# A quarter of peer_v's columns of the second token tile from gathered rows on VectorE

## Chip, cores and metric

The kernel runs on one core of a Trainium2 chip. Its time is the device time of one execution in microseconds; lower is better. Engine names in the profile: PE is TensorE (matmuls), PEld its weight loads, DVE is VectorE, ACT is ScalarE, POOL is GpSimd, SP is SyncE, which issues most DMAs.

## What is computed

One layer of a decoder over 288 tokens: 256 of a prompt, in two token tiles of 128, and 32 sample tokens. The change lies in the PEER feed-forward layer. It picks 16 experts for each of 8 heads, so 128 for a token, and adds up their rows of `V` (16384 rows of 2048 float32 numbers), each with its own weight:

```python
idx = e1 * PEER_KEYS + e2                  # (tokens, 8 heads, 16)
g = jax.nn.softmax(vs, axis=-1)
def block(args):
    xb, ib, gb = args
    ub = jnp.take(U, ib, axis=0)
    act = jax.nn.gelu(jnp.einsum('thkd,td->thk', ub, xb).astype(f32)) * gb
    vb = jnp.take(V, ib, axis=0)
    return jnp.einsum('thk,thkd->td', act.astype(V.dtype), vb).astype(c.dtype)
```

## The kernel before

The stages run one behind another: the mixer, the PEER queries and top-k, the products with `U`, the sum over `V` (here called peer_v), and the tail with its gate and norm. The products with `U` gather rows by index, one gather of 128 rows of 8 KB for each of a token tile's 128 experts, and VectorE takes the dot products.

The sum over `V` for the 256 prompt tokens reads all of `V` instead. GpSimd, VectorE, ScalarE and TensorE first spread the weights out into `dense`, which holds for each expert e1, e2 and each prompt token the weight or zero, with e1 on the partitions. Then a loop runs over the 128 values b of e2; this text calls a pass a tile. In tile b SP loads the 128 rows of `V` whose e2 is b (1 MB, into `natural[b % 2]`, in the buffer called ring), and TensorE multiplies them by `dense[:, b, :]` and adds into the eight PSUM banks `ps[4 * i + 2 * hf + c]`: i is the token tile, hf the half of 1024 columns and c its quarter of 512.

Each float32 product is made of three matmuls of rounded numbers. ScalarE casts the weights to `act_h` and each half of the rows to `vh` (v_high); VectorE takes the rests, `act_l` and `vl` (v_low). The matmuls are vh by act_h, vh by act_l and vl by act_h: for a half, two token tiles and two quarters, 12, and 24 for a tile.

What sets the order: each engine's instructions run in program order and wait on counting semaphores. TensorE starts half hf of tile b when `vh` is there, and half 0 also only when `act_l` is (`al_done`). ScalarE may write `vh` of a half when TensorE is done with that half of the tile before (`v_done`), and SP loads tile b + 2 when VectorE has made both halves of `vl` of tile b (`vl_done`). VectorE's loop is in `dve_peer`: act_l (L1458), the two halves of vl (L1462), and then, in some tiles, work for the sample tokens.

The 32 sample tokens spread over 128 partitions, four to a token, with 32 experts each. Their rows are gathered by POOL (L1115) into two buffers `srow`. After every odd tile up to 63 `sample_dot` (L1444) takes a dot product with a gathered row of `U`; after each of the tiles 74 to 105 `sample_add` (L1452 for the first, then L1454) adds a weighted row of `V` into `acc`. POOL gathers the next row when VectorE is done with the buffer. `o.settle()` makes VectorE wait for the ends of its own earlier instructions.

At the end ScalarE and VectorE copy the PSUM banks of token tile 0 and 1 into `otok`, and TensorE turns them.

Of the kernel before, what the change touches and what calls it, by code (L numbers as in the profile page):

```python
# [29 lines left out]
P = 128  # L30
# [77 lines left out]
def build(nc, ins, outs):  # L108
    ctx = ExitStack()
    with ctx:  # L110
# [944 lines left out]
        vh = alias("v_high", ring_at + 16384, 2, 1024)  # L1055
        vl = alias("v_low", ring_at + 16384 + 8192, 2, 1024)
        otok = wk(19700, 2, D)
        COLS = [slice(0, P), slice(P, 2 * P), slice(2 * P, NI)]

        def sp_peer(sp):  # L1060

            sp.wait_ge(sem("q_used"), 4 * KD)
            sp.dma_start(keyn, ins["peer_keys"][0].rearrange("h c k d -> k (h c) d")).then_inc(sem("key_in"), 16)

            for s in range(2):
                sp.wait_ge(sem("dot_done"), NG - NG % NR + s - (NR if NG % NR <= s else 0) + 1)
                sp.dma_start(natural[s], v_v[:, s, :]).then_inc(sem(f"v_in{s}"), 16)
            with sp.Fori(1, PK // 2) as i:
                for s in range(2):
                    sp.wait_ge(sem("vl_done"), i * 4 + (2 * s - 2))  # L1070
                    sp.dma_start(natural[s], v_v[:, ds(i * 2 + s, 1), :].rearrange("a b d -> a (b d)")).then_inc(
                        sem(f"v_in{s}"), 16)

        def pool_peer(pool):

            def gather(n):
                pool.wait_ge(sem("idx_ready"), n // 32 + 1)
                if n >= NR:
                    pool.wait_ge(sem("dot_done"), n - NR + 1)
                pool.indirect_dma_start(rows[n % NR], None, u_rows,  # L1080
                                        bass.IndirectOffsetOnAxis(ap=idx[:, n:n + 1], axis=0)).then_inc(
                    sem(f"g_in{n % NR}"), 16)

            def onehots(g, js):
                s, t = g % 2, 4 * g
                if g >= 2:
                    pool.wait_ge(sem("g_done"), g - 1)
                for j in js:
                    m = pool.tensor_scalar(ohA[s][:, j, :], iota[:], ex3[:, 0, t + j:t + j + 1], ex3[:, 2, t + j:t + j + 1],  # L1089
                                           ALU.is_equal, ALU.mult)  # L1090
# [18 lines left out]
            for half, (table, done) in enumerate(((u_rows, "s_dot"), (v_rows, "s_added"))):  # L1109
                for j in range(NS_):  # L1110
                    if j >= 2:
                        pool.wait_ge(sem(done), j - 1)
                    elif half:
                        pool.wait_ge(sem("s_dot"), NS_ - 1 + j)
                    pool.indirect_dma_start(srow[j % 2], None, table,  # L1115
                                            bass.IndirectOffsetOnAxis(ap=idx[:, NG + j:NG + j + 1], axis=0)).then_inc(
                        sem(f"s_in{j % 2}"), 16)

        def pe_peer(pe):
            pe.wait_ge(sem("key_in"), 16)  # L1120
# [68 lines left out]
            def tile(b, slot, first, last):  # L1189
                for hf in range(2):  # L1190
                    pe.wait_ge(sem("vh_done"), b * 2 + (hf + 1))
                    if hf == 0:
                        pe.wait_ge(sem("al_done"), b + 1)
                    for i in range(2):
                        a_h, a_l = (a[:, slot, i * P:(i + 1) * P] for a in (act_h, act_l))
                        for a in (a_h, a_l):
                            for c in range(2):
                                pe.matmul(ps[4 * i + 2 * hf + c], a, vh[:, hf, 512 * c:512 * c + 512],  # L1198
                                          start=first and a is a_h, stop=False)
                    pe.wait_ge(sem("vl_done"), b * 2 + (hf + 1))  # L1200
                    for i in range(2):
                        for c in range(2):
                            m = pe.matmul(ps[4 * i + 2 * hf + c], act_h[:, slot, i * P:(i + 1) * P],  # L1203
                                          vl[:, hf, 512 * c:512 * c + 512], start=False, stop=last)
                    m.then_inc(sem("v_done"), 1)
# [6 lines left out]
            tile(PK - 2, 0, False, False)  # L1212
            tile(PK - 1, 1, False, True)

            pe.wait_ge(sem("s_added"), NS_)
            for k in range(KD):
                c = k // 4
                pe.wait_ge(sem("o_copied0"), c + 1)
# [8 lines left out]
        def act_peer(act, o):  # L1227
# [29 lines left out]

            def softmax_exp(i, groups):
                act.wait_ge(sem("idx_ready"), groups)
                o.do(act.activation(gt[:, COLS[i]], gt[:, COLS[i]], ACT.Exp), sem("vexp_ready"))  # L1260

            def values(i):
                act.wait_ge(sem("dot_done"), P * (i + 1))
                o.do(act.activation(val[:, COLS[i]], val[:, COLS[i]], ACT.Gelu_apprx_tanh), sem("gelu_done"))
# [42 lines left out]
            gates_high(0)  # L1307
            for b in range(PK):
                if b == 70:
                    act.wait_ge(sem("s_dot"), NS_)  # L1310
                    o.do(act.activation(val[:, COLS[2]], val[:, COLS[2]], ACT.Gelu_apprx_tanh), sem("gelu_done"))
                act.wait_ge(sem(f"v_in{b % 2}"), 16 * (b // 2 + 1))
# [10 lines left out]
        def dve_peer(v, o):  # L1323
# [60 lines left out]
            def softmax(i):  # L1384
# [4 lines left out]
                v.wait_ge(sem("vexp_ready"), i + 1)  # L1389
# [4 lines left out]
                o.do(v.tensor_tensor(g, g, bc(gsum[:, 1, at], TK), ALU.mult))  # L1394

            def gated(i):
                v.wait_ge(sem("gelu_done"), i + 1)
# [44 lines left out]
            def sample_dot(j):  # L1442
                v.wait_ge(sem(f"s_in{j % 2}"), 16 * (j // 2 + 1))
                o.do(v.tensor_tensor_reduce(srow[j % 2], srow[j % 2], cS, 1.0, 0.0, ALU.mult, ALU.add,  # L1444
                                            val[:, NG + j:NG + j + 1]), sem("s_dot"))

            def sample_add(j):
                v.wait_ge(sem(f"s_in{j % 2}"), 16 * (NS_ // 2 + j // 2 + 1))
                a = val[:, NG + j:NG + j + 1]
                o.settle()  # L1450
                if j == 0:
                    o.do(v.tensor_scalar(acc, srow[0], a, None, ALU.mult), sem("s_added"))  # L1452
                else:
                    o.do(v.scalar_tensor_tensor(acc, srow[j % 2], a, acc, ALU.mult, ALU.add), sem("s_added"))  # L1454

            for b in range(PK):
                v.wait_ge(sem("ah_done"), b + 1)
# [12 lines left out]
            v.wait_ge(sem("v_done"), 2 * PK)  # L1470
            for c in range(4):
# [133 lines left out]
        def _(sp):  # L1605
            for i, (t0, n) in enumerate(TOK):
                src = ins["x_prompt"][0, t0:t0 + n, :] if i < 2 else ins["x_sample"].rearrange("b s d -> (b s) d")
                sp.dma_start(xin[0:n, i, :], src).then_inc(sem(f"x_in{i}"), 16)
# [355 lines left out]
```

## Time and profile before

| | us |
|---|---|
| Median of 3 runs | 2604.55 (2595.22 to 2608.69) |
| The profiled execution | 2601.44 |
| Its span, first to last instruction | 2599.7 |
| Peer_v stage in it | 1694.9 to 2428.0 |
| TensorE busy in the span | 1747.0 (67%) |
| VectorE busy | 1905.9 (73%) |
| ScalarE busy | 666.5 (26%) |
| POOL busy | 474.4 (18%) |

The shares are means over stages with different limits, so they say little about one stage; the views by stretch of time, by line, and in order of time do. Idle time in brackets of a timeline row stands ahead of the instruction and names what ended it.

### The profile page before, as it was taken

The numbers are of one execution on the slowest core, as the hardware profiler recorded it, in microseconds if no ns is written. First come the engines' busy times: TensorE is split into PE (matmuls) and PEld (weight loads), VectorE is DVE, ScalarE is ACT, GpSimd is POOL, SyncE is SP. The second block draws the span as 40 slices with busy tenths as digits, with TensorE's granted clock in tenths as the row PEclk, the third lists the DMA queues.
The fourth block names the chain that finished last, engine by engine and source line by source line (L and its number), as shares of the span: only waits on it lengthen the run. The fifth ranks groups of instructions, "written<-read, shape, count | busy, mean of one in ns | idle before, by whom it ended". The sixth has DMA issues, their size and how long they took to land. (4 is left out here: it accounts for less than half of the span.)

```text
span 2599.7 us, 24892 instructions
## 1 busy us (share of the span) xinstructions
PE 1747.0 (67%) x8393; PEld 1426.5 (55%) x8393; DVE 1905.9 (73%) x2892; ACT 666.5 (26%) x1092; POOL 474.4 (18%) x530
## 2 busy tenths in 40 slices
PE   7899992689997600000000331699999999999897
PEld 6677772466797600000000331577888877778697
DVE  3269889546666699999999878666666668865566
ACT  2210000321234300000001442244444444444443
POOL 0000000000000123333324996810000011100000
PEclk9879996777898755555555555899999999999998
DMA  6214440133454579999988999077777769965453
GB/s 162 91 41 145 137 129 32 59 109 117 128 161 118 190 265 345 371 375 422 409 323 309 374 373 395 36 257 276 286 277 277 261 254 355 357 239 182 132 143 104
DMA packets 228628, 585.92 MB, mean 225 GB/s; under 512 B 24340, under 2 KB 170388, under 8 KB 170388
## 3 DMA queue, kind: packets, MB, share of 16 engines
q0 software_dynamic: 46080, 335.56, 34.0%
q1 hardware_dynamic: 182484, 249.61, 29.5%
q8 instruction: 27, 0.44, 0.1%
q14 instruction: 37, 0.30, 0.0%
HBM read 573.01 MB, written 12.13 MB: 225 GB/s over the span
## 5 line engine op out<-in xcount | busy, mean ns | idle before, releaser
L1335 DVE CUSTOM_DVE_ANT_0 ring<-ring,ps 128x2048 f32<-128x2048 f32 x205 | 466.4, 2280 | 40.6 <-DMA ring<-in_peer_u,work 39.7
L1462 DVE TENSOR_TENSOR v_low<-ring,v_high 128x1024 fp32r<-128x1024 f32 x256 | 315.0, 1231 | 225.0 <-ACT v_high L1316 224.8
L1080 POOL DMA_INDIRECT ring<-in_peer_u,work x205 | 197.2, 962 | 1192.8 <-DVE work L1381 876.5
L1316 ACT CAST v_high<-ring 128x1024 fp32r<-128x1024 f32 x256 | 268.2, 1048 | 266.3 <-DMA ring<-in_peer_v 147.4
L1198 PE MATMUL ps<-v_high,act_h 128*128 128x512 f32 x1024 | 325.6, 399 | 10.0 <-ACT v_high L1316 9.2
L1198 PE MATMUL ps<-v_high,act_l 128*128 128x512 f32 x1024 | 322.9, 396 | 0.0
L261 PE MATMUL ps<-low,ring 128*128 128x288 f32 x1280 | 315.6, 410 | 6.5 <-DVE low L303 6.5
L1181 PE MATMUL ps<-ident,work 128*128 128x128 f32 x6 | 1.8, 439 | 460.2 <-DVE work L1399 460.2
L261 PEld LDWEIGHTS ps<-low,ring 128*128 128x128 f32 x1280 | 246.0, 192 | 76.4 <-issue 7.7
L1203 PE MATMUL ps<-v_low,act_h 128*128 128x512 f32 x1024 | 281.3, 396 | 0.0
L1173 PE MATMUL ps<-work 128*128 128x128 f32 x512 | 107.9, 378 | 232.4 <-POOL work L1089 232.4
L1181 PEld LDWEIGHTS ps<-ident,work 128*128 128x128 f32 x6 | 1.0, 212 | 460.7 <-DVE work L1399 460.7
L1173 PEld LDWEIGHTS ps<-work 128*128 128x128 f32 x512 | 92.6, 272 | 248.0 <-POOL work L1089 248.0
L1198 PEld LDWEIGHTS ps<-v_high,act_h 128*128 128x128 f32 x1024 | 190.0, 188 | 65.9 <-DVE act_l L1458 13.4
L1203 PEld LDWEIGHTS ps<-v_low,act_h 128*128 128x128 f32 x1024 | 193.6, 189 | 46.3
L1198 PEld LDWEIGHTS ps<-v_high,act_l 128*128 128x128 f32 x1024 | 193.2, 189 | 46.1
L440 DVE TENSOR_TENSOR part_l<-ring,part_h 128x512 fp32r<-128x512 f32 x160 | 108.2, 690 | 94.1 <-ACT part_h L424 93.8
L1089 POOL TENSOR_SCALAR work<-iota,ex 128x128 f32<-128x128 f32 x192 | 157.6, 830 | 16.1 <-ACT rs L1268 13.2
L424 ACT CAST part_h<-ring 128x512 fp32r<-128x512 f32 x160 | 98.5, 621 | 144.1 <-PE ps L386 141.3
L1335 DVE CUSTOM_DVE_ANT_0 low<-low,ps 128x2048 f32<-128x2048 f32 x51 | 116.3, 2280 | 8.8 <-DMA low<-in_peer_u,work 8.3
L1829 ACT COPY work<-ps 128x288 f32 x40 | 15.9, 399 | 304.8 <-PE ps L261 304.8
L1305 ACT CAST act_h<-work 128x256 fp32r<-128x256 f32 x128 | 52.0, 407 | 156.2 <-PE ps L1203 155.5
(368 smaller groups left out, 2955.6 us busy)
## 6 DMA issues: line engine op xcount, KB each, us to landing
ring<-in_peer_v SPq DMA_DIRECT2D x128, 1024.0 KB, 5.5
ring<-in_w_in SPq DMA_DIRECT2D x20, 2048.0 KB, 8.3
ring<-in_w_out SPq DMA_DIRECT2D x16, 1024.0 KB, 5.8
ring<-in_w_ple_gate SPq DMA_DIRECT2D x16, 1024.0 KB, 5.8
out<-work SPq DMA_DIRECT2D x37, 256.0 KB, 3.2
work<-in_state_mlstm_C SPq DMA_DIRECT2D x32, 256.0 KB, 4.8
ring<-in_peer_w_q SPq DMA_DIRECT2D x8, 1024.0 KB, 5.6
ring<-in_w_glu SPq DMA_DIRECT2D x4, 1024.0 KB, 5.1
```

Of the source, the lines that this page charges most:

```text
L261: m = pe.matmul(ps[2 * s + c][:, 0:T], ring[:, s, k * WB + c * P:k * WB + (c + 1) * P], rhs[:, k, :], start=(k == 0), stop=(k == kt - 1))
L424: o.do(act.copy(part_h[:, q, :], natural[s][:, 512 * k:512 * k + 512]), sem("high_done"))
L440: o.do(v.tensor_tensor(part_l[:, q, :], src, part_h[:, q, :].bitcast(F32), ALU.subtract), sem("low_done"))
L1080: pool.indirect_dma_start(rows[n % NR], None, u_rows, bass.IndirectOffsetOnAxis(ap=idx[:, n:n + 1], axis=0)).then_inc(sem(f"g_in{n % NR}") ...
L1089: m = pool.tensor_scalar(ohA[s][:, j, :], iota[:], ex3[:, 0, t + j:t + j + 1], ex3[:, 2, t + j:t + j + 1], ALU.is_equal, ALU.mult)
L1173: m = pe.matmul(ps[2 + s][:, j * P:(j + 1) * P], ohA[s][:, j, :], ohB[s][:, j, :], start=True, stop=True)
L1198: pe.matmul(ps[4 * i + 2 * hf + c], a, vh[:, hf, 512 * c:512 * c + 512], start=first and a is a_h, stop=False)
L1203: m = pe.matmul(ps[4 * i + 2 * hf + c], act_h[:, slot, i * P:(i + 1) * P], vl[:, hf, 512 * c:512 * c + 512], start=False, stop=last)
L1305: o.do(act.copy(act_h[:, b % 2, :], dense[:, b, :]), sem("ah_done"))
L1316: o.do(act.copy(vh[:, hf, :], natural[b % 2][:, 1024 * hf:1024 * hf + 1024]), sem("vh_done"))
L1335: o.do(v.tensor_tensor_reduce(rows[k % NR], rows[k % NR], cT[k // P], 1.0, 0.0, ALU.mult, ALU.add, val[:, k:k + 1]), sem("dot_done"))
L1462: o.do(v.tensor_tensor(vl[:, hf, :], natural[b % 2][:, 1024 * hf:1024 * hf + 1024], vh[:, hf, :].bitcast(F32), ALU.subtract), sem("vl_done"))
```

## The change

For the second token tile (i = 1) the first quarter of the output columns (hf = 0, c = 0, columns 0 to 511) no longer comes from matmuls. Bank `ps[4]` stays unused. POOL gathers, for each of that token tile's 128 experts, the first 512 columns of its row of `V` for all 128 tokens at once (128 rows of 2 KB) into one of two buffers `vb`, and VectorE multiplies each by the token's weight in `val` and adds it to `vacc`. There are 128 such gathers and 128 such additions, one for each tile b. A shift of the indices by 2 makes them point at quarter rows. Several semaphores are merged into one with larger counts, as `s_dot` and `s_added` are into `s_used`. The diff, cut to its core:

```diff
+        DG = 512
+        vb = [low[:, KD * T + 2 * D:KD * T + 2 * D + 512], wk(O_OH + 2048, 1, 512)[:, 0, :]]
+        vacc = wk(X + NI, 1, 512)[:, 0, :]
...
-            for half, (table, done) in enumerate(((u_rows, "s_dot"), (v_rows, "s_added"))):
-                for j in range(NS_):
...
+            def late_rows(k):
+
+                if k >= 2:
+                    pool.wait_ge(sem("vb_used"), k - 1)
+                pool.indirect_dma_start(vb[k % 2], None, v_rows.rearrange("e (c d) -> (e c) d", d=DG),
+                                        bass.IndirectOffsetOnAxis(ap=idx[:, P + k:P + k + 1], axis=0)).then_inc(
+                    sem(f"vb_in{k % 2}"), 16)
+
+            def sample_rows(j):
+
+                if j >= 2:
+                    pool.wait_ge(sem("s_used"), j - 1)
+                pool.indirect_dma_start(srow[j % 2], None, u_rows if j < NS_ else v_rows,
...
+            pool.wait_ge(sem("idx_ready"), 10)
+            for j in range(2):
+                late_rows(j)
+                sample_rows(j)
+            for b in range(PK):
+                if b + 2 < P:
+                    late_rows(b + 2)
+                if b % 2 == 1 and b // 2 < NS_:
+                    sample_rows(b // 2 + 2)
+                if 74 <= b < 74 + NS_ - 2:
+                    sample_rows(NS_ + b - 74 + 2)
...
-                            for c in range(2):
+                            for c in range(i * (1 - hf), 2):
                                 pe.matmul(ps[4 * i + 2 * hf + c], a, vh[:, hf, 512 * c:512 * c + 512],
...
-                        for c in range(2):
+                        for c in range(i * (1 - hf), 2):
                             m = pe.matmul(ps[4 * i + 2 * hf + c], act_h[:, slot, i * P:(i + 1) * P],
...
             dots(NG)
+            o.do(v.tensor_scalar(idx[:, COLS[1]], idx[:, COLS[1]], 2, None, ALU.logical_shift_left), sem("idx_ready"))
             gated(1)
...
+            def late_add(k):
+                v.wait_ge(sem(f"vb_in{k % 2}"), 16 * (k // 2 + 1))
+                a = val[:, P + k:P + k + 1]
+                o.settle()
+                if k == 0:
+                    o.do(v.tensor_scalar(vacc, vb[0], a, None, ALU.mult), sem("vb_used"))
+                else:
+                    o.do(v.scalar_tensor_tensor(vacc, vb[k % 2], a, vacc, ALU.mult, ALU.add), sem("vb_used"))
...
+                late_add(b)
                 if b % 2 == 1 and b // 2 < NS_:
                     sample_dot(b // 2)
...
-                o.do(v.tensor_copy(otok[:, 1, 512 * c:512 * c + 512], ps[4 + c]), sem("o_copied1"))
+                o.do(v.tensor_copy(otok[:, 1, 512 * c:512 * c + 512], vacc if c == 0 else ps[4 + c]), sem("o_copied1"))
```

How the instructions stand now. On TensorE, half 0 of a tile (the weights act_h and act_l of token tile 0, then of 1, then the rests) before:

```order
L1198 MATMUL ps<-v_high,act_h 128x512 x2
L1198 MATMUL ps<-v_high,act_l 128x512 x2
L1198 MATMUL ps<-v_high,act_h 128x512 x2
L1198 MATMUL ps<-v_high,act_l 128x512 x2
L1203 MATMUL ps<-v_low,act_h 128x512 x4
```

and after the change:

```order
L1220 MATMUL ps<-v_high,act_h 128x512 x2
L1220 MATMUL ps<-v_high,act_l 128x512 x2
L1220 MATMUL ps<-v_high,act_h 128x512
L1220 MATMUL ps<-v_high,act_l 128x512
L1225 MATMUL ps<-v_low,act_h 128x512 x3
```

In half 0 the second token tile has one matmul where it had two, for each of the three kinds; half 1 is unchanged.

On VectorE, tiles 0 and 1 at the end of which the first dot product (L1444, listed as ISA) stands, from act_l of tile 1, before:

```order
L1458 TENSOR_TENSOR act_l<-work,act_h 128x256
L1462 TENSOR_TENSOR v_low<-ring,v_high 128x1024 x2
L1444 ISA low,work<-low 128x2048
L1444 ISA work 128x1
L1458 TENSOR_TENSOR act_l<-work,act_h 128x256
L1462 TENSOR_TENSOR v_low<-ring,v_high 128x1024 x2
```

and after, where L1490, L1494, L1486 and L1467 are act_l, v_low, the new addition and the dot product:

```order
L1490 TENSOR_TENSOR act_l<-work,act_h 128x256
L1494 TENSOR_TENSOR v_low<-ring,v_high 128x1024 x2
L1486 SCALAR_TENSOR_TENSOR work<-work 128x512
L1467 ISA low,work<-low 128x2048
L1467 ISA work 128x1
L1490 TENSOR_TENSOR act_l<-work,act_h 128x256
L1494 TENSOR_TENSOR v_low<-ring,v_high 128x1024 x2
L1486 SCALAR_TENSOR_TENSOR work<-low,work 128x512
```

The addition stands between v_low and the dot product in an odd tile, and between v_low and the next act_l in an even one.

On VectorE among the sample additions (L1454, after the change L1477), before:

```order
L1458 TENSOR_TENSOR act_l<-work,act_h 128x256
L1462 TENSOR_TENSOR v_low<-ring,v_high 128x1024 x2
L1454 SCALAR_TENSOR_TENSOR low<-low,work 128x2048
L1458 TENSOR_TENSOR act_l<-work,act_h 128x256
L1462 TENSOR_TENSOR v_low<-ring,v_high 128x1024 x2
L1454 SCALAR_TENSOR_TENSOR low<-work,low 128x2048
```

and after:

```order
L1490 TENSOR_TENSOR act_l<-work,act_h 128x256
L1494 TENSOR_TENSOR v_low<-ring,v_high 128x1024 x2
L1486 SCALAR_TENSOR_TENSOR work<-low,work 128x512
L1477 SCALAR_TENSOR_TENSOR low<-low,work 128x2048
L1490 TENSOR_TENSOR act_l<-work,act_h 128x256
L1494 TENSOR_TENSOR v_low<-ring,v_high 128x1024 x2
L1486 SCALAR_TENSOR_TENSOR work<-work 128x512
L1477 SCALAR_TENSOR_TENSOR low<-work,low 128x2048
```

Each tile there has two additions behind its v_low, the new one of 512 columns and the sample one of 2048, ahead of the next act_l.

## Rows read from the trace of the kernel before

**Rows 1.** Windows: start:end, length, busy PE, PEld, DVE, ACT, POOL, PEclk, DMA share, GB/s.
```profile
1694.90:2057.70 362.80, 361.20 (x1537) 289.29 (x1538) 248.41 (x257) 153.72 (x192) 34.24 (x33) 1.00 0.78 279
2057.70:2113.70 56.00, 56.00 (x241) 45.07 (x241) 28.85 (x32) 24.19 (x31) 0.48 (x1) 1.00 0.59 206
2113.70:2304.60 190.90, 184.73 (x769) 143.41 (x768) 161.39 (x128) 76.71 (x96) 32.57 (x30) 0.99 0.92 341
2304.60:2428.00 123.40, 123.40 (x528) 98.95 (x528) 60.76 (x65) 51.56 (x64) 0.00 (x0) 1.00 0.52 176
```
**Rows 2.** Chain that ended last, peer_v stage: start us, us, what.
```profile
2057.69 1.86 PE ps L1198 x8
...
2113.69 1.87 PE ps L1198 x8
...
2304.60 2.07 PE ps L1198 x8
```
**Rows 3.** Timeline of tile 33 and after: start us, us, engine, line, operation.
```profile
1883.74 0.63 PE L1198 MATMUL ps<-v_high,act_h 128*128 128x512 f32 x2
...
1884.25 1.04 ACT L1316 CAST v_high<-ring 128x1024 fp32r<-128x1024 f32 x1
...
1885.33 1.22 DVE L1462 TENSOR_TENSOR v_low<-ring,v_high 128x1024 fp32r<-128x1024 f32 x1 [1.83 <-ACT v_high L1316]
...
1886.47 2.29 DVE L1444 CUSTOM_DVE_ANT_0 low<-low 128x2048 f32<-128x2048 f32 x1
...
1888.68 0.42 DVE L1458 TENSOR_TENSOR act_l<-work,act_h 128x256 fp32r<-128x256 f32 x1
...
1889.04 0.94 POOL L1115 DMA_INDIRECT low<-in_peer_u,work  x1 [10.24 <-DVE work L1444]
...
1889.34 0.62 PE L1198 MATMUL ps<-v_high,act_h 128*128 128x512 f32 x2
...
1890.93 1.22 DVE L1462 TENSOR_TENSOR v_low<-ring,v_high 128x1024 fp32r<-128x1024 f32 x1 [0.64 <-ACT v_high L1316]
...
1898.97 1.06 ACT L1316 CAST v_high<-ring 128x1024 fp32r<-128x1024 f32 x1 [2.50 <-DMA ring<-in_peer_v]
```
**Rows 4.** Groups by line, whole span: busy us, mean ns.
```profile
L1454 DVE SCALAR_TENSOR_TENSOR low<-work,low 128x2048 f32<-128x2048 f32 x16 | 37.6, 2351 | 3.3 <-DMA work<-in_peer_v,work 1.4
...
L988 DVE SCALAR_TENSOR_TENSOR work<-work,ps 128x512 f32<-128x512 f32 x32 | 23.6, 746 | 26.4 <-PE ps L807 26.2
```
**Rows 5.** Timeline of VectorE among the sample additions.
```profile
2198.18 1.23 DVE L1462 TENSOR_TENSOR v_low<-ring,v_high 128x1024 fp32r<-128x1024 f32 x1 [0.65 <-ACT v_high L1316]
2199.54 2.35 DVE L1454 SCALAR_TENSOR_TENSOR low<-low,work 128x2048 f32<-128x2048 f32 x1
2201.81 0.42 DVE L1458 TENSOR_TENSOR act_l<-work,act_h 128x256 fp32r<-128x256 f32 x1
2202.14 1.27 DVE L1462 TENSOR_TENSOR v_low<-ring,v_high 128x1024 fp32r<-128x1024 f32 x1
```
**Rows 6.** DMA view of 2140 to 2290 us: totals, v loads (us to landing).
```profile
DMA packets 7291, 53.16 MB, mean 354 GB/s; under 512 B 802, under 2 KB 802, under 8 KB 802
...
ring<-in_peer_v SPq DMA_DIRECT2D x25, 1024.0 KB, 7.4
```
**Rows 7.** DMA view of 2305 to 2420 us: v loads.
```profile
ring<-in_peer_v SPq DMA_DIRECT2D x20, 1024.0 KB, 5.3
```
**Rows 8.** Windows of 10 us among the sample additions.
```profile
2160.00:2170.00 10.00, 8.68 (x37) 7.05 (x38) 7.59 (x7) 4.71 (x6) 0.96 (x2) 1.00 0.91 311
2220.00:2230.00 10.00, 9.53 (x41) 7.45 (x40) 8.67 (x7) 4.09 (x5) 1.01 (x2) 1.00 1.00 397
2290.00:2300.00 10.00, 8.39 (x29) 6.69 (x30) 6.36 (x5) 4.31 (x6) 0.85 (x1) 0.83 0.82 323
```
**Rows 9.** Timeline of TensorE behind its longest wait there.
```profile
2291.61 0.72 PE L1198 MATMUL ps<-v_high,act_h 128*128 128x512 f32 x2 [2.10 <-ACT v_high L1316]
```
**Rows 10.** Timeline of VectorE before the one-hots.
```profile
1630.26 0.29 DVE L1399 TENSOR_TENSOR work<-work 128x128 f32<-128x128 f32 x1 [0.38 <-ACT work L1264]
```

More of the change, by code:

```diff
@@ L1066, in sp_peer @@
                 sp.wait_ge(sem("dot_done"), NG - NG % NR + s - (NR if NG % NR <= s else 0) + 1)
-                sp.dma_start(natural[s], v_v[:, s, :]).then_inc(sem(f"v_in{s}"), 16)
+                sp.dma_start(natural[s], v_v[:, s, :]).then_inc(sem(f"nat_row_in{s}"), 16)
             with sp.Fori(1, PK // 2) as i:
@@ L1071, in sp_peer @@
                     sp.dma_start(natural[s], v_v[:, ds(i * 2 + s, 1), :].rearrange("a b d -> a (b d)")).then_inc(
-                        sem(f"v_in{s}"), 16)
+                        sem(f"nat_row_in{s}"), 16)
         def pool_peer(pool):
@@ L1108, in pool_peer @@
             pool.wait_ge(sem("idx_ready"), 9)
-            for half, (table, done) in enumerate(((u_rows, "s_dot"), (v_rows, "s_added"))):
-                for j in range(NS_):
[L1111 to L1117, printed above, removed]
+            def late_rows(k):
[8 more added lines that the diff above has]
+                pool.indirect_dma_start(srow[j % 2], None, u_rows if j < NS_ else v_rows,
+                                        bass.IndirectOffsetOnAxis(ap=idx[:, NG + j % NS_:NG + j % NS_ + 1], axis=0)).then_inc(
+                    sem(f"s_in{j % 2}"), 16)
+            pool.wait_ge(sem("idx_ready"), 10)
[9 more added lines that the diff above has]
+                    sample_rows(NS_ + b - 74 + 2)
         def pe_peer(pe):
@@ L1213, in pe_peer @@
             tile(PK - 1, 1, False, True)
-            pe.wait_ge(sem("s_added"), NS_)
+            pe.wait_ge(sem("s_used"), 2 * NS_)
             for k in range(KD):
@@ L1259, in softmax_exp @@
                 act.wait_ge(sem("idx_ready"), groups)
-                o.do(act.activation(gt[:, COLS[i]], gt[:, COLS[i]], ACT.Exp), sem("vexp_ready"))
+                o.do(act.activation(gt[:, COLS[i]], gt[:, COLS[i]], ACT.Exp), sem("act_gates"))
             def values(i):
                 act.wait_ge(sem("dot_done"), P * (i + 1))
-                o.do(act.activation(val[:, COLS[i]], val[:, COLS[i]], ACT.Gelu_apprx_tanh), sem("gelu_done"))
+                o.do(act.activation(val[:, COLS[i]], val[:, COLS[i]], ACT.Gelu_apprx_tanh), sem("act_gates"))
                 act.wait_ge(sem("ex3_done"), i + 1)
@@ L1309, in act_peer @@
                 if b == 70:
-                    act.wait_ge(sem("s_dot"), NS_)
-                    o.do(act.activation(val[:, COLS[2]], val[:, COLS[2]], ACT.Gelu_apprx_tanh), sem("gelu_done"))
-                act.wait_ge(sem(f"v_in{b % 2}"), 16 * (b // 2 + 1))
+                    act.wait_ge(sem("s_used"), NS_)
+                    o.do(act.activation(val[:, COLS[2]], val[:, COLS[2]], ACT.Gelu_apprx_tanh), sem("act_gates"))
+                act.wait_ge(sem(f"nat_row_in{b % 2}"), 16 * (b // 2 + 2))
                 for hf in range(2):
@@ L1388, in softmax @@
                 at = slice(PH * i, PH * i + m)
-                v.wait_ge(sem("vexp_ready"), i + 1)
+                v.wait_ge(sem("act_gates"), (1, 3, 4)[i])
                 o.do(v.tensor_reduce(gsum[:, 0, at], g, AX.X, ALU.add))
@@ L1396, in gated @@
             def gated(i):
-                v.wait_ge(sem("gelu_done"), i + 1)
+                v.wait_ge(sem("act_gates"), (2, 5, 6)[i])
                 o.settle()
@@ L1444, in sample_dot @@
                 o.do(v.tensor_tensor_reduce(srow[j % 2], srow[j % 2], cS, 1.0, 0.0, ALU.mult, ALU.add,
-                                            val[:, NG + j:NG + j + 1]), sem("s_dot"))
+                                            val[:, NG + j:NG + j + 1]), sem("s_used"))
             def sample_add(j):
@@ L1451, in sample_add @@
                 if j == 0:
-                    o.do(v.tensor_scalar(acc, srow[0], a, None, ALU.mult), sem("s_added"))
+                    o.do(v.tensor_scalar(acc, srow[0], a, None, ALU.mult), sem("s_used"))
                 else:
-                    o.do(v.scalar_tensor_tensor(acc, srow[j % 2], a, acc, ALU.mult, ALU.add), sem("s_added"))
+                    o.do(v.scalar_tensor_tensor(acc, srow[j % 2], a, acc, ALU.mult, ALU.add), sem("s_used"))
+            def late_add(k):
[6 more added lines that the diff above has]
+                    o.do(v.scalar_tensor_tensor(vacc, vb[k % 2], a, vacc, ALU.mult, ALU.add), sem("vb_used"))
             for b in range(PK):
@@ L1470, in dve_peer @@
             v.wait_ge(sem("v_done"), 2 * PK)
+            o.settle()
             for c in range(4):
-                o.do(v.tensor_copy(otok[:, 1, 512 * c:512 * c + 512], ps[4 + c]), sem("o_copied1"))
+                o.do(v.tensor_copy(otok[:, 1, 512 * c:512 * c + 512], vacc if c == 0 else ps[4 + c]), sem("o_copied1"))
             for k in range(KD):
@@ L1607, in _ @@
                 src = ins["x_prompt"][0, t0:t0 + n, :] if i < 2 else ins["x_sample"].rearrange("b s d -> (b s) d")
-                sp.dma_start(xin[0:n, i, :], src).then_inc(sem(f"x_in{i}"), 16)
+                sp.dma_start(xin[0:n, i, :], src).then_inc(sem(f"nat_row_in{i}"), 16)
             v = sem("vec_in")
@@ L1705, in _ @@
                 if q == 0:
-                    pe.wait_ge(sem(f"x_in{i}"), 16)
+                    pe.wait_ge(sem(f"nat_row_in{i}"), 16)
                 if g >= 4:
```

## Prediction

> **What bounds the kernel now.** I first read the windows table by stretch, because the change lives in one stage, peer_v, from 1694.9 to 2428 us. Calling a pass over one of the 128 blocks of expert rows a tile, the chain that ended last gives the marks: tile 64 starts at 2057.69, tile 74 at 2113.69, tile 106 at 2304.60 [rows 2]. The four stretches [rows 1] are tiles 0 to 63 (362.8 us; VectorE makes a sample dot product after every odd tile), 64 to 73 (56.0; no sample work), 74 to 105 (190.9; a sample addition after every tile) and 106 to 127 (123.4; none). TensorE is busy for all but some 8 us of 733.1, at a granted clock of 0.99 to 1.00, which is the 2.4 GHz level. Its unit is the tile of 24 matmuls: 1883.74 to 1889.34 is 5.60 us [rows 3], 0.2333 us each. But two others stand close behind, and each is nearest where sample work is.
>
> VectorE, after an odd tile [rows 3]: with S the tile's first matmul (1883.74), the second v_low subtraction starts at S+1.59, since ScalarE casts that half only after TensorE gave its buffer back (1884.25); it ends at S+2.81. The dot product follows at S+2.73, act_l for the next tile at S+4.94, and the next tile's first matmul, which needs act_l, starts at S+5.60. So VectorE's chain is as long as the tile itself: no slack.
>
> The DMA engines, in the additions: 2 MB a tile (1 MB of v rows, 1 MB gathered), 354 GB/s over 2140 to 2290, and a v load takes 7.4 us to land [rows 6], against 5.3 us where no gather runs beside it [rows 7]. There the tile is already 190.9/32 = 5.97 us.
>
> **The change part by part.** *Removed:* 3 of 24 matmuls a tile, 128 x 3 x 0.2333 = 89.6 us of TensorE work; a tile of TensorE alone becomes 4.90 us (2.10 + 2.80 by halves). This is paid out only where TensorE sets the pace.
>
> *Added on VectorE:* 128 multiply-adds of 128x512, put between v_low and the sample work or the next act_l, each behind a settle. The trace has no such form from SBUF; the nearest rows are 0.746 us (L988, 512 columns, one operand in PSUM) and a quarter of 2.351 us, 0.59 us (L1454, 2048 columns) [rows 4]. I take 0.75, since the fixed part of an instruction doesn't shrink with its columns. The settle: L1454 starts 0.13 us after v_low ends (2199.41 to 2199.54) [rows 5], where a dot product without it starts 0.08 before [rows 3]. In all 0.88 us later for what stands behind (0.72 by the lower row).
>
> *Added on POOL's queue and the DMA engines:* 128 gathers of 128 rows x 2 KB, 0.26 MB a tile. POOL issues one in 0.94 us and stands idle otherwise [rows 3]; the gather is released two tiles ahead (two buffers), so it lies 9.8 us or more before its use. Sample gathers queue behind it on POOL, one issue later. Cost there: nothing, as long as it lands within that time; the cover is those two tiles.
>
> *Tiles 0 to 63.* The odd tile's chain grows by 0.88: next tile at S+6.48, not S+4.90. act_l and the dot product are in VectorE's program order behind the addition, so the wait holds TensorE. The even tile has no dot product; VectorE has act_l ready at about S+4.0 (2.81 + 0.88 + 0.42, less the 0.08 of overlap), under 4.90, so TensorE sets it. Pair: 6.48 + 4.90 = 11.38, before 11.20: 32 x 0.18 = +6. The stretch moves 0.52 MB more per pair, 3.67 MB in 11.38 us or 323 GB/s, so loads come later; a load must land within pair - 2.81 - 1.25 (first cast 1.05, then 0.2 to the matmul) = 7.3 us, and one beside a gather took 6.8 before (1892.15 to 1898.97) [rows 3]. A quarter more of a gather adds some 0.7. I put 2 us on misses. Together **+8** (ends +1, by the 0.59 us row, and +18).
>
> *Tiles 64 to 73 and 106 to 127*, 32 in all: VectorE has slack, TensorE could do 4.90. The load now binds: its loop is 2.81 + landing + 1.25 for two tiles. At 5.3 us [rows 7] that is 9.36, under 9.8; with 0.26 MB beside it, 0.7 us at 354 GB/s [rows 6], landing is 6.0 and the pair 10.06, a tile 5.03. 32 x (5.60 - 5.03) = **-18** (ends -22 at 4.90 and -10 at 5.3).
>
> *Tiles 74 to 105.* VectorE's own sum: act_l to v_low 0.33, two v_low 2.50, settle 0.13, add 0.75, settle 0.13, L1454 to act_l 2.27 [rows 5] = 6.11 us, TensorE 4.90. DMA: 2.097 + 0.262 = 2.36 MB a tile; at the 354 GB/s of the same mix [rows 6] 6.67 us. I take that row, as it is this stretch itself: 32 x 6.67 = 213 against 191, **+22**. Ends: 6.11, if the engines reach the 397 GB/s of a single stretch [rows 8] (5.94 us, VectorE then binds), +4; and 7.2, if a row of 2 KB costs a good 40% of one of 8 KB instead of a quarter, +39.
>
> Here the trace and a page speak differently. The rows show 354 GB/s over the stretch and 397 in 10 us of it. The Trainium skill, "DMA: Bandwidth & Descriptors", section "Where 436 GB/s comes from", says that the memory side binds at about 358 GB/s for a core, the fabric at 435. By 358 the term would be 2.36/358, 6.59 us a tile, an estimate from that page, +20 instead of +22; by 435 VectorE's 6.11 would bind, which is the first rival below. The 397 stands against 358 as a hard ceiling.
>
> *Edges.* The index shift before the gates falls in the 0.38 us that VectorE waits for ScalarE's gelu anyway [rows 10]; the first late gather may hold tile 1 for a microsecond, which the 2 us for misses cover; the last copy of a quarter comes from SBUF in place of PSUM. Nothing more for each.
>
> Sum: +8 - 18 + 22 = **+12 us**. On the profiled execution's 2601.4 us this gives 2613; that execution lies 3 us under the median of 2604.55, so the forecast on the median is **2617 us**.
>
> **The rivals.**
> 1. *DMA has room.* Loads land in 5.7 us everywhere and the additions run at VectorE's 6.11: +6 - 22 + 4 = -12, 2593 us. For it: 397 GB/s [rows 8]. Against: 7.4 us landings and the present 5.97 us a tile, with VectorE not full [rows 1]. The Trainium skill's 435 GB/s, named above, would lead here.
> 2. *Loads fall behind (slower).* With three streams, v loads miss their time in tiles 0 to 63 as they now do only in the additions. It decides where a landing passes 7.3 us: at 7.8, pair 11.86, 32 x 0.66 = +21; the additions at 7.2, +39; the rest at 5.3, -10: +50, 2655 us. For it: 323 GB/s comes near the 354 of the stretch that already waits. Against: the v load and the sample gather of a pair start some microseconds apart.
> 3. *The clock falls.* TensorE now idles 1.6 us after each odd tile and 1.8 in each addition tile. In the trace a 2.10 us wait before 2291.61 [rows 9] was followed by a granted clock of 0.83 over that 10 us, part of it at the 1.2 GHz level; waits of 1.3 us in 2160 to 2170 left it at 1.00 [rows 8]. That drop took 29 matmuls where 39 to 43 ran, say 1.7 us beyond the wait. If each odd tile brought one: 32 x 1.7 = +54; with the rest as forecast, 2671 us. Against: the new gaps are shorter than the one that did it.
> 4. *The addition is hidden*, because act_l or the dot product doesn't hold TensorE: then tiles 0 to 63 would run 4.90 to 5.2, -13 to -40, and the whole ends near 2585. Against it stands the exact 5.60 of [rows 3].
>
> **How the numbers follow.** Forecast as worked out 0.57, rival 1 0.17, rival 2 0.17, rival 3 0.04, rival 4 0.05. Bounds: the terms' ends sum to -17 and +47, not likely all at once; with rival 2 reaching +50, 2592 to 2648 leaves out about 2 in 10. Of changes over 0.5%, 13 us, which is about what a measurement of this kernel can tell from none: the forecast lies just below this; I give slower 0.47 (0.26 of the forecast's share, rivals 2 and 3), same 0.45 (the other 0.31 and most of rival 1), faster 0.08.
>
> **What would show it.** Right: 2688 matmuls in place of 3072 in the stage; tiles 0 to 63 in 360 to 378 us with TensorE waiting for act_l some 1.5 us after each odd tile; tiles 74 to 105 in 200 to 220 us with DMA share above 0.9 and landings of 7.5 us or more; tiles from 106 on at 4.9 to 5.2 us, waiting for v loads. Wrong: a pair in the first stretch under 11 us, a granted clock under 0.95 there, additions of 128x512 far from 0.75 us, or VectorE waiting for its quarter rows.

## Result and profile after the change

The changed kernel takes 2614.33 us (median of 20 runs) against 2603.74 for the kernel before on the same chip: ratio of the runs 1.0032, 95% interval 1.0017 to 1.0047, so 0.3% slower. One of the 20 took 7410 us at a granted clock of 0.20 and isn't in the ratio. The profiled execution has a span of 2615.2 us, before 2599.7. Of these 15.5 us the peer_v stage brings 11.1 (744.0 us from the first matmul to the last, before 732.9). The stage starts 1.4 us earlier, and what follows it is 5.8 us longer at a granted clock of 0.75 in its first 47 us, where the profiled execution of before had 0.93. The change touches little there, a wait and the copy of one quarter. It can happen without the change: j_before_half below, which has none of it, is 4.7 us longer there at 0.78.

The first part of the page, busy time by engine with shares of the span:

```profile
PE 1684.8 (64%) x8009; PEld 1362.9 (52%) x8009; DVE 1995.9 (76%) x3021; ACT 661.7 (25%) x1092; POOL 695.6 (27%) x658
```

TensorE is busy 62 us less, VectorE 90 us more, POOL 221 us more. 384 matmuls fewer should have given 89.6 on TensorE; for the other 27 the matmuls that are left took longer, 7 of it behind the stage, and part of it by the clock (below). The windows by stretch, with the columns of [rows 1], begin at tiles 0, 64, 74 and 106:

```profile
1693.50:2069.60 376.10, 328.75 (x1344) 256.18 (x1344) 293.03 (x321) 151.68 (x194) 149.50 (x98) 0.98 0.88 315
2069.60:2121.00 51.40, 50.08 (x211) 39.30 (x212) 36.16 (x42) 23.50 (x30) 11.33 (x12) 1.00 0.78 269
2121.00:2324.60 203.60, 168.60 (x673) 127.07 (x671) 181.91 (x161) 75.93 (x98) 108.06 (x62) 0.97 0.95 363
2324.60:2437.50 112.90, 109.73 (x462) 86.08 (x462) 77.13 (x87) 50.29 (x63) 20.19 (x21) 1.00 0.69 238
```

Taken between tile starts (before's are 362.6, 56.0, 191.0 and 123.3), the stretches differ by +13.5, -4.7, +12.7 and -10.4 us. Tiles without sample work gain; both stretches with it lose more. Where TensorE was full or nearly so in [rows 1], it now idles 47 us in tiles 0 to 63 (376.10 - 328.75) and 35 in tiles 74 to 105.

**An odd tile of the first stretch**, timeline: start us, us, engine, line, operation, and in brackets the idle time before it and what ended it. L1494 is v_low, L1486 the new addition, L1467 the dot product, L1490 act_l.

```profile
1882.44 0.63 PE L1220 MATMUL ps<-v_high,act_h 128*128 128x512 f32 x2
...
1884.03 1.23 DVE L1494 TENSOR_TENSOR v_low<-ring,v_high 128x1024 fp32r<-128x1024 f32 x1 [1.82 <-ACT v_high L1338]
...
1885.38 0.75 DVE L1486 SCALAR_TENSOR_TENSOR work<-work 128x512 f32<-128x512 f32 x1
...
1886.05 2.28 DVE L1467 CUSTOM_DVE_ANT_0 work<-work,low 128x2048 f32<-128x2048 f32 x1
...
1886.68 2.48 POOL L1117 DMA_INDIRECT work<-in_peer_v,work  x1 [4.92 <-DVE work L1486]
...
1888.26 0.42 DVE L1490 TENSOR_TENSOR act_l<-work,act_h 128x256 fp32r<-128x256 f32 x1
...
1888.74 0.72 PE L1220 MATMUL ps<-v_high,act_h 128*128 128x512 f32 x2 [1.23 <-DVE act_l L1490]
```

This is [rows 3] with the addition in it. From v_low to act_l VectorE has no gap but the settle's 0.12 us; TensorE is done early and waits 1.23 us for act_l. The tile takes 1888.74 - 1882.44 = 6.30 us, the even one behind it 4.99, the pair 11.29.

**A late load**, some tiles earlier: ScalarE's and TensorE's timeline, then 10 us around it and two other such places, with the columns of [rows 1].

```profile
1765.84 1.04 ACT L1338 CAST v_high<-ring 128x1024 fp32r<-128x1024 f32 x1 [4.84 <-DMA ring<-in_peer_v]
...
1767.02 1.22 PE L1220 MATMUL ps<-v_high,act_h 128*128 128x512 f32 x2 [2.51 <-ACT v_high L1338]
```
```profile
1763.50:1773.50 10.00, 7.49 (x27) 5.68 (x26) 6.96 (x8) 3.35 (x4) 4.37 (x3) 0.83 0.94 339
1823.50:1833.50 10.00, 7.90 (x28) 6.08 (x27) 7.43 (x10) 3.35 (x4) 4.37 (x3) 0.83 0.88 313
1863.50:1873.50 10.00, 8.89 (x32) 7.15 (x33) 5.58 (x7) 4.63 (x6) 2.40 (x3) 0.83 0.87 309
```

The v load comes late, ScalarE waits 4.84 us for it and TensorE 2.51 for ScalarE. The two matmuls that follow take 1.22 us instead of 0.72, and the granted clock of these 10 us is 0.83, so part of them ran at the 1.2 GHz level. Five stretches of 10 us between 1743 and 1874 have 0.83 to 0.86, none between 1874 and 2069 does: where the clock falls, a late load is paid twice.

**The additions.** VectorE's timeline in a tile there (L1477 is the sample addition), POOL's gathers beside it (L1117 is the new one, L1125 the sample one), VectorE's waits for sample rows in the whole stretch (us in total, times, longest), then the DMA view of 2140 to 2290 as in [rows 6]:

```profile
2187.67 0.75 DVE L1486 SCALAR_TENSOR_TENSOR work<-low,work 128x512 f32<-128x512 f32 x1 [0.48 <-DVE v_low L1494]
2188.52 2.35 DVE L1477 SCALAR_TENSOR_TENSOR low<-low,work 128x2048 f32<-128x2048 f32 x1
2190.79 0.42 DVE L1490 TENSOR_TENSOR act_l<-work,act_h 128x256 fp32r<-128x256 f32 x1
2191.13 2.36 DVE L1494 TENSOR_TENSOR v_low<-ring,v_high 128x1024 fp32r<-128x1024 f32 x2
2193.61 0.75 DVE L1486 SCALAR_TENSOR_TENSOR work<-work 128x512 f32<-128x512 f32 x1
2194.78 2.35 DVE L1477 SCALAR_TENSOR_TENSOR low<-work,low 128x2048 f32<-128x2048 f32 x1 [0.42 <-DMA work<-in_peer_v,work]
```
```profile
2188.98 2.72 POOL L1117 DMA_INDIRECT low<-in_peer_v,work  x1 [2.12 <-DVE work L1486]
2192.00 1.17 POOL L1125 DMA_INDIRECT low<-in_peer_v,work  x1 [0.30 <-issue]
2194.64 0.94 POOL L1117 DMA_INDIRECT work<-in_peer_v,work  x1 [1.47 <-DVE work L1486]
```
```profile
DVE low L1477 <- DMA work<-in_peer_v,work: 7.4, 7, 2.2
DVE low L1477 <- DMA low<-in_peer_v,work: 2.5, 4, 1.3
```
```profile
DMA packets 8574, 54.87 MB, mean 366 GB/s; under 512 B 1123, under 2 KB 1123, under 8 KB 2631
...
ring<-in_peer_v SPq DMA_DIRECT2D x24, 1024.0 KB, 8.2
```

Without waits VectorE's five operations stand almost end to end: from start to start 0.34 + 2.36 + 0.12 + 0.85 + 2.27 = 5.94 us a tile, and 13 of the 32 tiles take 5.94 to 6.00. Most of the others wait for a v load or a sample row, up to 8.03 us. For sample rows VectorE waits 9.9 us in all, before 1.8. Their gather now stands behind the new one on POOL: here the addition that frees the buffer ends at 2190.87 and the gather starts at 2192.00, on the median 1.12 us behind, before 0.27.

### The profile page after: what moved, and what is told of

Its sections match the earlier page's. It is cut to its first block and busy times, and to the rows that moved or that the text cites. A ratio compares the mean times of both kernels' runs of the same rounds, so it can differ in the third digit from the quotient of the medians.

```text
span 2615.2 us, 24605 instructions
## 1 busy us (share of the span) xinstructions
PE 1684.8 (64%) x8009; PEld 1362.9 (52%) x8009; DVE 1995.9 (76%) x3021; ACT 661.7 (25%) x1092; POOL 695.6 (27%) x658
## 5 line engine op out<-in xcount | busy, mean ns | idle before, releaser
L1494 DVE TENSOR_TENSOR v_low<-ring,v_high 128x1024 fp32r<-128x1024 f32 x256 | 309.3, 1224 | 124.5 <-ACT v_high L1338 121.2
L1220 PE MATMUL ps<-v_high,act_h 128*128 128x512 f32 x896 | 303.8, 409 | 89.0 <-DVE act_l L1490 63.3
L1220 PE MATMUL ps<-v_high,act_l 128*128 128x512 f32 x896 | 296.2, 400 | 0.0
L1225 PE MATMUL ps<-v_low,act_h 128*128 128x512 f32 x896 | 253.8, 400 | 0.0
L1220 PEld LDWEIGHTS ps<-v_high,act_h 128*128 128x128 f32 x896 | 165.8, 192 | 155.9 <-DVE act_l L1490 97.4
L1117 POOL DMA_INDIRECT work<-in_peer_v,work x64 | 129.3, 2020 | 256.5 <-DVE work L1486 256.2
L1225 PEld LDWEIGHTS ps<-v_low,act_h 128*128 128x128 f32 x896 | 171.5, 191 | 41.0
L1220 PEld LDWEIGHTS ps<-v_high,act_l 128*128 128x128 f32 x896 | 171.3, 191 | 40.6
L1117 POOL DMA_INDIRECT low<-in_peer_v,work x64 | 86.4, 1349 | 151.3 <-DVE work L1486 149.2
```

What stands on the lines that cost most here:

```text
L1117: pool.indirect_dma_start(vb[k % 2], None, v_rows.rearrange("e (c d) -> (e c) d", d=DG), bass.IndirectOffsetOnAxis(ap=idx[:, P + k:P + k + ...
```

## Experiments

Two causes were in question: VectorE's order, with the addition ahead of dot product and act_l, and transfers, with v loads that land too late beside the new gathers. The lengths by stretch of all kernels, in us, taken between tile starts in each profiled execution (the last stretch to 0.23 us, one matmul, behind the start of the last matmul):

| | tiles 0-63 | 64-73 | 74-105 | 106-127 | stage | ratio to before, 95% |
|---|---|---|---|---|---|---|
| before | 362.6 | 56.0 | 191.0 | 123.3 | 732.9 | |
| after | 376.1 | 51.3 | 203.7 | 112.9 | 744.0 | 1.0032 (1.0017 to 1.0047) |
| a_no_gather | 363.3 | 49.4 | 194.9 | 107.9 | 715.6 | 0.9940 (0.9919 to 0.9962) |
| b_no_add | 390.8 | 53.2 | 192.8 | 109.9 | 746.7 | 1.0016 (0.9994 to 1.0038) |
| c_pe_cut | 340.7 | 50.3 | 192.1 | 108.8 | 691.9 | 0.9805 (0.9781 to 0.9828) |
| d_between | 370.3 | 53.8 | 195.4 | 117.9 | 737.4 | 1.0022 (1.0008 to 1.0036) |
| g_half | 362.7 | 49.1 | 202.5 | 107.8 | 722.1 | 0.9942 (0.9923 to 0.9962) |
| h_half_between | 341.5 | 49.1 | 194.5 | 107.5 | 692.6 | 0.9831 (0.9814 to 0.9849) |
| i_half_between_spread | 341.0 | 54.9 | 170.8 | 117.5 | 684.2 | 0.9799 (0.9778 to 0.9821) |
| j_before_half | 358.3 | 56.0 | 194.8 | 122.7 | 731.8 | 0.9996 (0.9976 to 1.0016) |

The kernels a to d ran beside before on one chip (2604.42 us), the others on another (2604.91). A row is one execution, and the executions of one kernel lie 1 to 30 us apart, so a difference of a few us between rows shows little by itself; the ratios are those of all runs.

**a_no_gather**: the additions stay, the gathers go.

```diff
             def late_rows(k):
-                if k >= 2:
-                    pool.wait_ge(sem("vb_used"), k - 1)
-                pool.indirect_dma_start(vb[k % 2], None, ...
+                pass
...
             def late_add(k):
-                v.wait_ge(sem(f"vb_in{k % 2}"), 16 * (k // 2 + 1))
...
```

> The changed kernel without its quarter-row gathers: VectorE still makes the 128 additions, from two buffers that are set to zero once, so the quarter of the output is left out. Theory (VectorE's order: the addition stands ahead of the dot product and of act_l): the first stretch, tiles 0 to 63, keeps its pair of 6.40 + 4.88 = 11.28 us, so about 361 us and the late loads at its start go; tiles 74 to 105 run at VectorE's 5.94, 190 us; the rest at 4.9. Stage about 710 us against 744, time about 2580. Rival (the gathers make the v loads late, and that sets the first stretch): its pair falls to 10.5 us, 336 us, stage about 685, time about 2555.

**b_no_add**: the gathers stay, the additions go. POOL is released by v_low, as SP's loads are.

```diff
                 if k >= 2:
-                    pool.wait_ge(sem("vb_used"), k - 1)
+                    pool.wait_ge(sem("vl_done"), 2 * k - 2)
+                    pool.wait_ge(sem(f"vb_in{k % 2}"), 16 * (k // 2))
...
-                late_add(b)
...
```

> The changed kernel with its gathers but without the additions on VectorE (the quarter of the output is left out); POOL issues a gather when VectorE is done with the v_low of the tile two before. Theory (VectorE's order): an odd tile's chain is back at 5.60 us, a pair at 10.5, so tiles 0 to 63 take 336 us and some 15 for late loads, about 350 against 376; tiles 74 to 105 run at the DMA engines' pace, 6.2 to 6.4, about 200; the rest 5.1. Stage about 715, time about 2588. Rival (loads made late by the gathers): tiles 0 to 63 stay at 370 or more, time 2605 or more.

**c_pe_cut**: neither, so the 384 matmuls are left out with nothing in their place (the two edits above).

> The 384 matmuls are left out and nothing takes their place: no gathers, no additions (the quarter of the output is left out). This is what the removed TensorE work is worth with what stood behind it before. Theory: not the 89.6 us, since VectorE's chain holds each odd tile at 5.60 and the additions at 5.8 or more: pairs of 10.5 in tiles 0 to 63 (336 us), 5.9 a tile in 74 to 105 (188), 4.9 in the other 32 (157): stage about 685 against 733, time about 2557. Rival (TensorE alone set the pace): 4.9 everywhere, stage 630, time about 2510.

Measured: 2589.23, 2607.91 and 2556.66 us. First stretch of a, b and c, with the columns of [rows 1]:

```profile
1694.30:2057.60 363.30, 322.59 (x1344) 251.88 (x1344) 292.65 (x321) 152.95 (x194) 36.10 (x33) 1.00 0.80 279
```
```profile
1699.60:2090.40 390.80, 345.03 (x1344) 268.21 (x1344) 247.74 (x257) 151.94 (x193) 146.15 (x98) 0.93 0.83 302
```
```profile
1695.30:2036.00 340.70, 323.29 (x1344) 251.56 (x1344) 247.42 (x257) 152.23 (x193) 34.35 (x33) 0.99 0.82 297
```

c came as expected: only some 48 us of the 89.6 are to be had even for nothing (41 in the stage, in an execution 10 us above c's median), since VectorE and the loads stand close behind TensorE. a came as by the theory of VectorE's order: additions alone cost 22.6 us over c in this stretch, and nearly all its pairs are 6.30 + 4.99. The theory that VectorE's order is all of it fell with b: gathers alone, without any addition, cost 50.1 us over c there, more than both together (376.1, 35.4 over c). Pairs of tiles run 4.99 and 7.6, then 6.5 and 5.4. The row of b shows where: the same 1344 matmuls are busy 345 us at 0.93 against 323 at 0.99, so 22 of the 50 us are slower matmuls, as behind the late load above. Its profiled execution took 2625.99 us, 18 above its median, so 50 is on the high side. Why more loads are late there than in the changed kernel is open; its gathers are released by the same event as the v loads, and that wasn't tried apart.

**d_between**: the order without the loads. The addition of tile b is made in tile b + 1 between the two halves of v_low, where VectorE waits for ScalarE anyway, and POOL issues the sample gather ahead of the new one. The two moves weren't tried apart.

```diff
+                    if hf == 0 and b:
+                        late_add(b - 1)
-                late_add(b)
...
             for b in range(PK):
-                if b + 2 < P:
-                    late_rows(b + 2)
                 if b % 2 == 1 and b // 2 < NS_:
                     sample_rows(b // 2 + 2)
...
+                if b + 2 < P:
+                    late_rows(b + 2)
...
```

> The changed kernel with each addition moved: the addition of tile b is made in tile b+1 between its two v_low halves, where VectorE waits for ScalarE, and no longer ahead of the dot product and act_l; the sample gather is issued ahead of the late gather. Theory (VectorE's order): an odd tile is 5.6 us again, a pair 10.5, with more late loads since the same bytes come in less time: tiles 0 to 63 in 345 to 360 us, 74 to 105 about 195, the rest 5.1: time about 2585 to 2595. Rival (the DMA engines set the first stretch): 370 us or more there, time within 5 us of 2614.

Measured: 2612.0 us, so the rival's numbers. TensorE's waits in tiles 0 to 63 (us in total, times, longest), in the changed kernel and in d:

```profile
PE ps L1220 <- DVE act_l L1490: 28.8, 23, 1.3
PE ps L1220 <- ACT v_high L1338: 19.5, 9, 3.0
```
```profile
PE ps L1220 <- ACT v_high L1338: 34.9, 25, 3.5
PE ps L1220 <- DVE act_l L1490: 6.1, 14, 0.7
```

Most of the wait for act_l goes, and late loads, which hold v_high, come in its place (tiles of 8.54 and 7.43, 7.68 and 6.55, 7.76 and 6.47 us): 370.3 us instead of 376.1. Only the additions gain as meant, 203.7 to 195.4, most of them at a steady 6.03. There VectorE no longer waits for sample rows at all, where it had waited 9.9 us; how much of the 8.3 comes from POOL's order and how much from VectorE's stays open. In tiles 0 to 63 VectorE waited for no sample row in the changed kernel either.

**g_half**: the loads alone. A v load is split into its two halves of 1024 columns; each is issued when v_low of that half of tile b is made, so half 0 starts one half earlier than the whole row did. ScalarE waits for each half by itself (`LOADED` names a semaphore for each buffer and half). What the earlier start and what the smaller wait is worth wasn't tried apart.

```diff
                 for s in range(2):
-                    sp.wait_ge(sem("vl_done"), i * 4 + (2 * s - 2))
-                    sp.dma_start(natural[s], v_v[:, ds(i * 2 + s, 1), :]...
+                    for h in range(2):
+                        sp.wait_ge(sem("vl_done"), i * 4 + (2 * s + h - 3))
+                        sp.dma_start(natural[s][:, 1024 * h:1024 * h + 1024], ...
...
-                act.wait_ge(sem(f"nat_row_in{b % 2}"), 16 * (b // 2 + 2))
                 for hf in range(2):
+                    act.wait_ge(sem(LOADED[b % 2][hf]), 16 * (b // 2 + 2))
```

> The changed kernel with each v load cut into two DMAs of 1024 columns, each issued when VectorE is done with the v_low of that half two tiles before, and waited for by ScalarE half by half: the first half leaves about 2 us sooner and only 0.5 MB has to land before a tile can start; bytes, additions and gathers stay. Theory 2 (v loads that land late, not a lack of bandwidth, cost the 14 us at tiles 0 to 63 and 8 us at 64 to 73 and 106 to 127, beside VectorE's chain): tiles 0 to 63 fall from 376 to VectorE's own 361, 74 to 105 to about 192, the rest to 4.9 a tile; stage about 712 against 744, time about 2583. Rival (the DMA engines are full): nothing moves by more than 5 us, time about 2612.

**h_half_between**: g_half and d_between together.

> Both constraints off: the addition moved between the two v_low halves as in the run before, and the v loads in halves. Theory 2: tiles 0 to 63 at pairs of 10.4 to 10.6 us, 335 to 342; 74 to 105 at 6.03, 193; the rest 4.9, 157: stage about 690, time about 2560, below the kernel before the change. Rival (bandwidth): 3.67 MB a pair at some 330 GB/s is 11.1 us, 356 us for tiles 0 to 63, time about 2590.

Measured: 2590.93 and 2561.11 us. First stretch of g, then of h with the additions, and the DMA view of h over 2120 to 2270 within the additions:

```profile
1697.10:2059.80 362.70, 322.61 (x1344) 251.75 (x1344) 291.58 (x321) 156.66 (x194) 149.37 (x98) 1.00 0.89 327
```
```profile
1691.50:2032.90 341.40, 323.69 (x1344) 250.70 (x1344) 292.68 (x320) 154.30 (x193) 115.39 (x98) 1.00 0.95 347
...
2082.10:2276.60 194.50, 165.87 (x674) 125.05 (x672) 182.04 (x160) 78.20 (x98) 83.55 (x62) 0.99 0.98 377
```
```profile
DMA packets 12542, 58.03 MB, mean 387 GB/s; under 512 B 1571, under 2 KB 1571, under 8 KB 9348
```

With half loads every pair of g behind the first is 6.30 + 4.99 and the stretch is 362.7, close to a's 363.3 without any gather: behind its first tile TensorE waits for no load, only for VectorE's chain, and the clock is 1.00. The additions of g stay at 202.5, where 192 was expected; VectorE waits 11.0 us there for sample rows, in h, with POOL's order changed, 3.6. With both, h has all the work of the change at the time of c, which does none of it (341.5 and 340.7). So each cause is shown, and each covers the other: in tiles 0 to 63 the order alone is worth 5.8 us, the loads alone 13.4, both 34.6. The ratios of all runs say the same of the whole time: from 1.0032 the order alone brings it to 1.0022, which is within the intervals, the loads alone to 0.9942, both to 0.9831. Short bandwidth wasn't the cause: h moves 347 GB/s in the first stretch where the changed kernel moves 315, and 387 in the additions. h beats both kernels of this case, by 1.7% that of before.

**i_half_between_spread**: h with the 32 sample additions in tile 65 and every even tile from 66 on, rather than in 74 to 105. The sample gates move up to tile 65 with them.

```diff
+        ADDS = [65] + list(range(66, 128, 2))
...
-                if 74 <= b < 74 + NS_:
-                    sample_add(b - 74)
+                if b in ADDS:
+                    sample_add(ADDS.index(b))
...
```

> As the run before, and the 32 sample additions of 2048 columns no longer one after each of the tiles 74 to 105 but one after tile 65 and each even tile from 66 to 126, so that no tile has two additions and a sample gather beside it each time. Theory 2: every pair of the stage about 10.5 to 10.8 us, 64 pairs 670 to 690 us, time 2540 to 2560. If bandwidth sets the pace: 64 pairs of 11.1, 710 us, time about 2580, no better than without the spreading.

Measured: 2553.29 us, as expected. Its last three stretches:

```profile
2036.40:2091.30 54.90, 50.63 (x211) 39.19 (x212) 46.80 (x48) 23.98 (x31) 20.56 (x16) 1.00 0.92 339
2091.30:2262.10 170.80, 160.58 (x673) 125.28 (x672) 148.74 (x145) 77.36 (x96) 58.31 (x48) 1.00 0.94 344
2262.10:2379.60 117.50, 110.36 (x463) 86.00 (x461) 101.25 (x98) 51.62 (x64) 36.85 (x30) 1.00 0.89 317
```

The pairs run 5.69 + 4.99 = 10.68 us from tile 74 to the end. In h the tiles from 64 on took 49.1 + 194.5 + 107.5 = 351.1 us, here 343.2. It is the best version, 2.0% below before.

**j_before_half**: half loads in the kernel before, as a control.

> The kernel before the change with its v loads in halves, as a control: there TensorE's 5.60 us set the pace, and only some 16 us of the stage were spent waiting, so the stage falls from 733 to 718 to 725 us and the time to 2590 to 2598. If halves were worth as much here as in the changed kernel (20 to 30 us), the gain of the halves would not come from the added gathers.

Measured: 2604.89 us, ratio 0.9996, so the expected gain isn't there. Its first stretch and its additions:

```profile
1698.60:2056.80 358.20, 358.20 (x1536) 288.35 (x1537) 247.63 (x257) 153.93 (x192) 37.10 (x33) 1.00 0.82 283
...
2112.80:2307.60 194.80, 183.67 (x769) 142.85 (x768) 159.47 (x128) 77.61 (x96) 42.71 (x30) 1.00 0.90 334
```

TensorE is busy every microsecond of the first stretch: the late loads of [rows 1], 4.3 us with the slower matmuls behind them, are gone, but 3.8 are lost in the additions. Half loads are worth something only behind the change, which made the loads late.

## Why the prediction was right

The time came within 3 us of the forecast (2614.33 against 2617). In tiles 0 to 63 and in the stretches without sample work the mechanism was the forecast one, with sizes that were off; in the additions it was not. That the sum came so close is luck: its three terms were off by +5.5, +2.9 and -9.3 us.

**Tiles 0 to 63: +8 forecast, +13.5 measured.** The order of events is as written: v_low, settle, addition (0.751 us on the mean of 64, forecast 0.75), dot product, act_l, TensorE waiting. act_l starts at S+5.82, which is the 4.94 + 0.88 of the forecast. But the odd tile takes 6.30, not 6.48: the next matmul follows act_l by 0.48, where the forecast kept the 0.66 of [rows 3], and in those 0.66 TensorE had itself been busy. So the kernel before had some 0.18 us of slack there, not none. The even tile is 4.99, not 4.90. Against j, whose first stretch has neither cause, VectorE's chain alone (g) is 362.7 - 358.3 = +4.4, forecast +6. The failing term is the late loads: forecast 2 us, measured 376.1 - 362.7 = 13.4 in the changed kernel against 362.6 - 358.3 = 4.3 before, so +9.1. By the forecast's own figures a load beside a sample gather lands after 6.8 + 0.7 = 7.5 us, past its limit of 7.3, so 2 us was too little. The median of all loads, 6.7 us over 1760 to 2000, says nothing of those that passed the limit, and the clock behind them wasn't counted: TensorE is busy 328.75 us where g needs 322.61, 6.1 of the 13.4.

**Tiles 64 to 73 and 106 to 127: -18 forecast, -15.1 measured.** Together 164.2 us, 5.13 a tile; forecast 5.03. With the loads out of the way (g) it is 4.90, the first end of that term.

**Tiles 74 to 105: +22 forecast, +12.7 measured.** Here the step itself was wrong. 354 GB/s [rows 6] was taken for the engines' limit in this mix, but it was only what the kernel before moved. The changed kernel moves 366, h 387 over 150 us with most tiles at a steady 6.03 us. VectorE's own chain, 5.94 us, is the floor (forecast 6.11), and late loads and sample rows add the rest, to 6.37 on the mean. The delay of the sample gathers behind the new ones was put at nothing; VectorE waited 9.9 us for their rows. The signs named for this term came all the same, 203.7 us, a DMA share of 0.95 and landings of 8.2, so they couldn't tell full engines from loads that come late. The Trainium skill, "DMA: Bandwidth & Descriptors", section "Where 436 GB/s comes from", gives about 358 GB/s, half of a stack's 716, as the limit of the memory side for a core. In this kernel, which runs on one core, 387 over 150 us lies above it, so here the measurement decides.

**The rivals.** DMA having room is right in the additions, but not in time saved, since loads can be late at a rate far from full. Loads falling behind happened in part: the changed kernel pays 13.4 us of it in the first stretch, b_no_add more. The clock fell as rival 3 says, but in the first stretch only behind late loads, not behind each odd tile: the waits of some 1.2 us after every odd tile of g left it at 1.00. One reading behind that rival was wrong. The 1.3 us of 2160 to 2170 are the part inside that window of a wait of 2.29 us, so the 2.10 of [rows 9] is not the longest there, and the longer one left the clock at 1.00 in the 10 us behind it:

```profile
2161.32 0.72 PE L1198 MATMUL ps<-v_high,act_h 128*128 128x512 f32 x2 [2.29 <-ACT v_high L1316]
```

In rival 4 the sum is off: 64 tiles at 4.90 to 5.2 instead of 5.60 would be 26 to 45 us less, not 13 to 40. The addition wasn't hidden in its place; in d's and h's place it mostly is.

## What to carry to other kernels

When work moves from one engine to another beside a stage where three of them are nearly level, count each one's chain between buffer release and next use, not its busy time: here taking away a quarter of a token tile's matmuls made the kernel some 10 us slower as it stood, 14 faster with the loads released by halves, and 44 faster when the addition had left act_l's path too. Two constraints of like length hide one another: undoing the one here showed almost nothing and the other less than half, so run both undone before either is dismissed. A rate read in a stage that waits is what it asked for, not what the engines can give.

## What the hardware showed unexpectedly

**POOL's gather issue grows inside a VectorE operation.** L1117 is the new gather, by buffer, with least, median and greatest ns:

```profile
L1117 POOL DMA_INDIRECT low<-in_peer_v,work x64: 940/946/3004, 1691.9 to 2420.7; - x64
L1117 POOL DMA_INDIRECT work<-in_peer_v,work x64: 940/2472/3022, 1694.5 to 2425.6; - x64
```

In the timeline of the odd tile it starts at 1886.68, 0.63 us into the dot product, and ends at 1889.16, 0.83 us behind the dot product's end at 1888.33. In the additions it did the same: 2188.98 to 2191.70, 0.83 behind the end of L1477 (2190.87). Where it starts while VectorE waits, as at 2194.64, it takes 0.94; and in [rows 3], where it starts at 1889.04, 0.02 us behind the start of a v_low subtraction (1889.02), it takes 0.94 too. This agrees with the Trainium skill, "SBUF — State Buffer", section "Who interferes with whom", which says that a VectorE instruction with two inputs in SBUF contends with a GpSimd one that reads SBUF, over ports that are an exclusive lock. The gather reads its indices from SBUF. POOL is busy 149.5 us in the first stretch, 115.4 in h, for the same 98 operations. For its quarter rows VectorE waited only 0.3 us in all. In the additions the sample gather waits behind the longer issue, as shown above; what that cost no run took apart, and c, which has no new gather, waited 8.1 us for sample rows too.

**A single late tile can bring the clock down.** Of the eight waits of TensorE over 2.05 us between 1693 and 2325 in the changed kernel, six (2.10 to 2.87 us) were followed by 10 us at a granted clock of 0.69 to 0.84, and two, the first of the stage (2.23 and 3.03 us), by 1.00. Of the shorter ones one was (1.76 us, 0.83); those of some 1.2 us, after every odd tile, were not. In the kernel before the first wait of the stage is 2.23 us too, and 0.83 followed it. So the length of a wait alone doesn't tell them apart, and what does is open.
